# A two-layer hybrid decoder step: weights, rows and semaphore clears carried across the seams between phases, and weight splits of the dilated attention moved from GpSimd to VectorE

## The diff under test

The change has these parts.

- A phase no longer ends with the block that clears its semaphores; SyncE clears them inside the next phase, behind that phase's first loads.
- The sample phase asks for the first up and down weights of MLP 0 and for the first four tiles of its rows (`load_ahead`), into buffers that both phases share. MLP 0 keeps its rows in the old attention staging area, asks for the first weight chunk of windowed attention while it stores, and does not wait for its last stores; its first two row tiles stay in SBUF for windowed attention, whose second and third weight chunks are loaded at once into areas of their own.
- The window projection writes its normalised rows into the accumulators of MLP 1, with no store and load between, and asks for MLP 1's first weights.
- In attention VectorE makes the low parts of all three chunks; the third chunk of the next group is asked for one step earlier.

```diff
+    def clear_spent(self, sp):
+
+        if self.env["spent"]:
+            for s in self.env["spent"].given:
+                sp.sem_clear(s)
+
     def __exit__(self, *error):
-        if not error[0]:
-            with self.nc.Block() as block:
-                @block.sync
-                def _(sp):
-                    for s in self.given:
-                        sp.sem_clear(s)
-        self.stack.close()
+        if self.env["spent"]:
+            self.env["spent"].stack.close()
+        self.env["spent"] = self
         return False
...
+        given = len(cfg["x_given"])
+        xn = [t[:, :] for t in cfg["x_given"]] or [sb(f"xn{i}", [P, D])[:, :] for i in range(2)]
...
         def staged(g, c):
+            if swa:
+                own = prob[:, :, :].rearrange("p h k -> p (h k)").rearrange("p (k n) -> p k n", k=KT)
+                return (*cfg["slots"], own)[c]
             at = SLOTS[(g * NCH + c) % len(SLOTS)]
             return cfg["w"][:, :, at:at + CHUNKS[c][0]]
...
         def lo_count(g, c, half):
 
-            if c == 1:
-                return w_lo[1], 2 * g + half + 1
-            return w_lo[0], 2 * ((NCH - 1) * g + c // 2) + half + 1
+            return w_lo, 2 * (NCH * g + c) + half + 1
...
-                load_x(0)
-                for c in cfg["first_loads"]:
-                    cfg["load_chunk"](sp, 0, c, staged(0, c))
+                if swa:
+                    for ready in cfg["x_stored"]:
+                        sp.wait_ge(*ready)
+                    for c in (1, 2):
+                        cfg["load_chunk"](sp, 0, c, staged(0, c))
+                else:
+                    load_x(0)
                 load_rope(0)
                 sp.dma_start(rt_s[0:NS, :], cst("rope_s", DRAM=True)[0:NS, :]).then_inc(rt_loaded, 16)
-                load_x(1)
-                sp.wait_ge(*lo_count(0, cfg["third_after"], 1))
-                cfg["load_chunk"](sp, 0, 2, staged(0, 2))
+                if not swa:
+                    load_x(1)
+                env["sems"].clear_spent(sp)
+                if not swa:
+                    sp.wait_ge(*lo_count(0, 0, 1))
+                    cfg["load_chunk"](sp, 0, 2, staged(0, 2))
                 sp.wait_ge(*banks.full(0, "x", 1))
...
-                    if n >= 0 and n % TILES == NT and n + 1 < N:
-                        sp.wait_ge(*lo_count(n // TILES + 1, 0, 1))
-                        cfg["load_chunk"](sp, n // TILES + 1, 2, staged(n // TILES + 1, 2))
+                    if (n + 1) % TILES == NT and n + 2 < N:
+                        sp.wait_ge(*lo_count((n + 2) // TILES, 0, 1))
+                        cfg["load_chunk"](sp, (n + 2) // TILES, 2, staged((n + 2) // TILES, 2))
...
+                        if swa and n < 0:
+                            x_transposes(n + 2)
                         for c in range(1, NCH):
                             project(n + 1, c)
-                    if n + 2 < N:
+                    if n + 2 < N and not (swa and n < 0):
...
-            @block.gpsimd
-            def _(pool):
-                for g in range(len(groups)):
-                    for half, ks in enumerate(halves_of_k):
-                        pool.wait_ge(w_hi, hi_count(g, 1, half))
-                        cols = slice(COL[1], COL[1] + CHUNKS[1][0])
-                        pool.tensor_tensor(w_parts[1][:, ks, cols], staged(g, 1)[:, ks, :], w_parts[0][:, ks, cols].bitcast(F32),
-                                           ALU.subtract).then_inc(w_lo[1], 1)
-
...
                 rest_of_weights(0, 0)
                 x_rest(0)
-                rest_of_weights(0, 2)
+                rest_of_weights(0, 1)
...
                         z_out(n + 1, 0)
+                        if n < 0:
+                            if swa:
+                                x_rest(1)
+                            rest_of_weights(0, 2)
...
+                    if (n + 1) % TILES == NT and n + 2 < N:
+                        rest_of_weights((n + 2) // TILES, 1)
...
-                    sp.dma_start(xt[n % 2][0:rows_of(n), :], cfg["x"][n * P:n * P + rows_of(n), :]).then_inc(x_loaded[n % 2], 16)
+                    sp.dma_start(acc[n][0:rows_of(n), :], cfg["x"][n * P:n * P + rows_of(n), :]).then_inc(x_loaded[n % 2], 16)
...
-                def store(n):
-                    sp.wait_ge(out_ready.sem, out_ready.done(n))
-                    sp.dma_start(cfg["out"][n * P:n * P + rows_of(n), :], yn[n % 2][0:rows_of(n), :]).then_inc(stored[n % 2], 16)
...
-                    if n >= 2:
-                        store(n - 2)
+                    if n == 6:
+                        sp.wait_ge(w_lo, 4)
+                        cfg["prefetch"](sp)
...
-                for par in range(2):
-                    sp.wait_ge(stored[par], 16 * len(range(par, NTT, 2)))
...
-                    if n >= 2:
-                        dve.wait_ge(stored[n % 2], 16 * (n // 2))
                     centre_and_gain(dve, t, rows, y[0:rows, :], o, gb).then_inc(normed.sem, 1)
-                    scale_and_shift(dve, link, t, rows, rstd_ready, n, o, bb).then_inc(out_ready.sem, 1)
+                    dve.wait_ge(normed.sem, normed.done(n))
+                    scale_and_shift(dve, link, t, rows, rstd_ready, n, o, bb)
 
...
+                        sp.wait_ge(*banks.full(BD - 1, "o"))
+                        cfg["prefetch"](sp)
+                        for m in range(4):
+                            sp.wait_ge(stored[m % 2], 16 * (m // 2 + 1))
+                            cfg["load_ahead"](sp, m)
...
-                for n in range(NTT):
-                    sp.dma_start(acc[0:rows_of(n), n, :], cfg["x"][n * P:n * P + rows_of(n), :]).then_inc(x_loaded[n], 16)
-                    if n == 1:
-                        load_up(0)
-                load_dn(0)
+                for n in range(len(cfg["x_loaded"]), NTT):
+                    sp.dma_start(acc[n][0:rows_of(n), :], cfg["x"][n * P:n * P + rows_of(n), :]).then_inc(x_loaded[n], 16)
+                env["sems"].clear_spent(sp)
...
-                    sp.dma_start(cfg["out"](m), acc[0:rows_of(m), m, :]).then_inc(stored, 16)
-                sp.wait_ge(stored, 16 * NTT)
+                    sp.dma_start(cfg["out"](m), acc[m][0:rows_of(m), :]).then_inc(stored[i // 5], 16)
+                    if i == 6:
+                        sp.wait_ge(stored[0], 16 * 5)
+                        cfg["prefetch"](sp)
+                if cfg["ends"]:
+                    sp.wait_ge(stored[0], 16 * 5)
+                    sp.wait_ge(stored[1], 16 * 4)
...
+        def prefetch_mlp(layer, up_raw, dn_raw):
+            def run(sp):
+                sp.dma_start(up_raw.rearrange("p (k n) -> p k n", n=FG), a["w_up"][layer].rearrange("(k p) (j n) -> j p k n", p=P, n=FG)[0])\
+                    .then_inc(f_sems[layer][0], 16)
+                sp.dma_start(dn_raw.rearrange("p (f n) -> p f n", f=FT), a["w_down"][layer].rearrange("(j f p) n -> j p f n", p=P, f=FT)[0])\
+                    .then_inc(f_sems[layer][1], 16)
+            return run
...
+                dict(heads=HC, qw=HC * DH, kw=KVC * DH, sinks=a["sinks_c"][0:1, :], x=x_mid[1][0:SEQ, :],
+                     xs=x_mid[1][SEQ:SEQ + NS, :], w_sems=[w_sems["c"]], out_norm=True, x_given=[w_group[:, n, :] for n in range(2)],
+                     chunks=[(2 * KVC * DH, [("qk", HC * DH, KVC * DH), ("v", 0, KVC * DH)]), (512, [("qk", 0, 512)]), (512, [("qk", 512, 512)])],
+                     slots=c_slots, prefetch=None, x_stored=[(f_sems[0][2], 16 * 5), (f_sems[0][3], 16 * 4)],
...
+        keys = key_stack.enter_context(nc.sbuf_tensor("sample_keys", [P, 9, WB], F32))
+        up_raw, dn_raw = (keys[:, 4 * i:4 * i + 4, :].rearrange("p b c -> p (b c)") for i in range(2))
         sample_and_projection(nc, env, dict(
+            keys=keys, prefetch=prefetch_mlp(0, up_raw, dn_raw),
+            load_ahead=lambda sp, n: sp.dma_start(w_group[:, n, :], x_mid[0][n * P:(n + 1) * P, :]).then_inc(f0_x[n], 16),
...
+        feed_forward(0, acc=[w_group[:, n, :] for n in range(NT)], up_raw=up_raw, dn_raw=dn_raw, x_loaded=f0_x,
+                     prefetch=lambda sp: load_chunk(sp, c_slots[0], 0, "c", c_ranges, a["w_in_c"][0]))
+        key_stack.close()
+        windowed()
...
+            up_raw, dn_raw = wo[:, 0:2 * D], wo[:, 2 * D:4 * D]
             window_sample_and_projection(nc, env, dict(
                 cache=a["cache_swa_kv"][0], zs=zs_c, sinks=a["sinks_c"][0:1, :], w=wo, wo=a["w_out_c"][0], x=x_mid[1], mix=mix_c,
-                out=x_mid[2], g=a["ln1_g"][1:2, :], b=a["ln1_b"][1:2, :]))
-        feed_forward(1)
+                acc=acc, prefetch=prefetch_mlp(1, up_raw, dn_raw), g=a["ln1_g"][1:2, :], b=a["ln1_b"][1:2, :]))
+            feed_forward(1, acc=acc, up_raw=up_raw, dn_raw=dn_raw, x_loaded=[None] * (NT + 1), prefetch=lambda sp: None)
 
```

(65 more changed lines are left out.)

61 lines of the change are left out of this document (29 added, 32 removed).

## The program it belongs to

```python
def reference(x_prompt, x_sample, ...):            # xp: 1024 tokens, xs: 8 x 8 tokens, width 1024, f32
    for layer in range(2):
        if layer == 0:                             # mixer A and B
            qa, ka, va, oa, logi, logf, qb, kb, vb = ab_project(xp, w_in_ab, b_gate_ab, pos_p)   # rope on qb, kb
            h_a, state = mlstm_prompt(qa, ka, va, logi, logf)
            for g in range(3):                     # dilation 1, 4, 16; 8 heads of 64
                o, l = dilated_prompt(qb[:, :, g], kb[:, :, g], vb[:, :, g], DIL_RATES[g], 128)
                outs.append(o); lses.append(l)
            mix_p = ab_output(h_a, oa, outs, lses, w_out_ab)
            # the same for xs, with the mLSTM state and the three key/value caches
        else:                                      # mixer C, 16 query heads, 2 key/value heads, window 128
            q, k, v = c_project(xp, w_in_c, pos_p)
            o, _ = banded_attention(q, k, v, 127, sinks_c)
            mix_p = o.reshape(1, 1024, 1024) @ w_out_c
            # the same for xs, with its cache
        xp = layer_norm(ALPHA * xp + mix_p, ln1_g, ln1_b)
        xp = layer_norm(ALPHA * xp + square(relu(xp @ w_up)) @ w_down, ln2_g, ln2_b)      # 1024 x 4096 x 1024
        # xs in the same way
    return xp, xs, states, key/value tails
```

## Baseline

| | |
|---|---|
| median of 3 runs | 3377.48 us (3377.15 to 3379.41) |
| profiled execution, its own time | 3374.86 us |
| its span | 3372.9 us |
| TensorE busy, mean granted clock | 3083.4 us (91%), 0.95 |
| VectorE, ScalarE, GpSimd busy | 1557.3, 903.1, 232.7 us |

### One profiled run, no edit

The page is one execution under the profiler, slowest core; times in us unless marked ns, Lnnn a source line. Parts: engine busy times, 40 slices in busy tenths (PEclk is TensorE's granted clock), DMA queues, the critical chain, the costliest instruction groups (busy, mean ns, idle before and its releaser), DMA issues. The chain is left out here.

```text
span 3372.9 us, 46633 instructions
## 1 busy us (share of the span) xinstructions
PE 3083.4 (91%) x18199; PEld 2624.7 (78%) x18199; DVE 1557.3 (46%) x3269; ACT 903.1 (27%) x1905; POOL 232.7 (7%) x249
## 2 busy tenths in 40 slices
PE   8999699899796996999999999499796999999997
PEld 4666588688685875889999897488685998899986
DVE  1333534434434674344444446355554444444447
ACT  1222223323223342211211113244333111112113
POOL 0000000100000110101110010100000110011000
PEclk9999699899898998999999999799898999999999
DMA  6000231253587873111111011310333111011111
GB/s 207 19 19 16 63 114 56 97 175 138 185 294 254 291 259 113 51 37 38 50 50 50 25 62 47 109 43 34 137 110 106 51 50 50 25 50 50 50 38 66
DMA packets 137170, 310.05 MB, mean 92 GB/s; under 512 B 15368, under 2 KB 64712, under 8 KB 135944
## 3 DMA queue, kind: packets, MB, share of 16 engines
q1 hardware_dynamic: 137032, 308.16, 27.0%
HBM read 266.16 MB, written 97.80 MB: 108 GB/s over the span
## 5 line engine op out<-in xcount | busy, mean ns | idle before, releaser
L2459 PE MATMUL f_ps_u<-f_xT_hi,f_up_hi 128*128 128x384 f32 (+1 forms) x1536 | 506.1, 330 | 22.8 <-DVE f_up_lo L2614 12.1
L2459 PE MATMUL f_ps_u<-f_xT_hi,f_up_lo 128*128 128x384 f32 (+1 forms) x1536 | 504.4, 328 | 0.0
L2459 PE MATMUL f_ps_u<-f_xT_lo,f_up_hi 128*128 128x384 f32 (+1 forms) x1536 | 504.2, 328 | 0.0
L2642 DVE TENSOR_TENSOR f_acc<-f_acc,f_ps_d 128x512 f32<-128x512 f32 x504 | 337.3, 685 | 208.5 <-PE f_ps_d L2479 208.5
L2479 PE MATMUL f_ps_d<-f_dn_hi,f_hT_hi 128*128 128x512 f32 x1080 | 411.8, 390 | 1.3 <-DVE f_acc L2642 1.3
L2479 PE MATMUL f_ps_d<-f_dn_lo,f_hT_hi 128*128 128x512 f32 (+1 forms) x1080 | 411.6, 390 | 0.0
L2629 DVE TENSOR_TENSOR f_hT_lo<-f_h,f_hT_hi 128x384 fp32r<-128x384 f32 (+1 forms) x192 | 146.0, 761 | 560.8 <-ACT f_hT_hi L2543 557.3
L2479 PE MATMUL f_ps_d<-f_dn_hi,f_hT_lo 128*128 128x512 f32 x960 | 373.9, 389 | 0.0
L2459 PEld LDWEIGHTS f_ps_u<-f_xT_hi,f_up_hi 128*128 128x128 f32 x1536 | 291.8, 190 | 25.8 <-issue 15.0
L2459 PEld LDWEIGHTS f_ps_u<-f_xT_lo,f_up_hi 128*128 128x128 f32 x1536 | 291.7, 190 | 1.1
L2459 PEld LDWEIGHTS f_ps_u<-f_xT_hi,f_up_lo 128*128 128x128 f32 x1536 | 291.4, 190 | 0.0
(11 more groups left out here) (435 smaller groups left out, 4484.0 us busy)
## 6 DMA issues: line engine op xcount, KB each, us to landing
f_up_raw<-in_w_up SPq DMA_DIRECT2D x32, 1024.0 KB, 7.4
f_dn_raw<-in_w_down SPq DMA_DIRECT2D x30, 1024.0 KB, 4.8
w_group<-in_w_in_ab SPq DMA_DIRECT2D x9, 2048.0 KB, 15.5
out<-in_cache_dil_kv SPq DMA_DIRECT2D x8, 2016.0 KB
g_xn<-in_x_prompt SPq DMA_DIRECT2D x16, 512.0 KB, 4.3
sp_keys<-in_cache_dil_kv SPq DMA_DIRECT2D x8, 1024.0 KB, 8.1
sp_keys<-in_cache_dil_kv SPq DMA_DIRECT2D x16, 512.0 KB, 9.1
w_group<-in_cache_dil_kv SPq DMA_DIRECT2D x8, 1024.0 KB
```

Source lines behind the costliest of these rows:

```text
L2459: last = pe.matmul(ps_u[b % 3][:, 0:w], wp[:, k, f * P:(f + 1) * P], xp[:, k, t0:t0 + w], start=(k == 0 and q == 0), stop=(k == KT - 1 and ...
L2642: dve.tensor_tensor(a, a, d, ALU.add).then_inc(d_free.sem, 1)
```

## Forecast, written ahead of the run

The prediction took TensorE, 91% busy, to bound the kernel, with idle or half clock time where the change acts. Its terms, 22 + 16 + 29 + 8 = 75 us, gave 3302 us, range 3278 to 3330.

## Measured

Run time went down by 2.5%.

| | before | changed |
|---|---|---|
| median | 3377.32 us (3370.76 to 3379.41, 4 runs) | 3289.86 us (3288.40 to 3297.93, 4 runs) |
| ratio | | 0.9749, 95% interval 0.9728 to 0.9770 |
| profiled execution, its own time and span | 3374.86, 3372.9 us | 3288.40, 3286.6 us |
| TensorE busy, mean granted clock | 3083.4 us, 0.950 | 3071.8 us, 0.959 |
| GpSimd busy | 232.7 us | 195.0 us |

What follows compares the result with a forecast made beforehand.

Steps and rivals of the forecast that it cites:

- The changes of group: Between two dilation groups: GpSimd's subtraction stall goes and the third chunk arrives in time; 11 us each, 22 in all.
- the clock: TensorE's clock falls less often, giving back a few us more, set against work that merely becomes the next wait.
- Into windowed attention: Seam from MLP 0: store, clear and load go, about 8 us, plus most of 11.5 us weight wait; 16 us.
- Into the two MLPs: Seams into MLP 0 and MLP 1: shorter waits for rows and split up weights; 12 and 17 us, 29 together.
- The other seams: Three remaining seams between phases: only the semaphore clear goes, by estimate 2 to 3 us each, 8 in all.
- The strongest way to the other side: At the seams: VectorE's splits delay copies, early loads delay stores, each seam loses its gain; about 3390 us, slower 0.02.

## Review

### Why the prediction was right in its sum and wrong in its terms

The measured outcome, 3377.3 to 3289.9 us, has one kind of cause in two places: TensorE's idle time and half clock where work is handed over. Between the same multiplications in the two traces, the two changes of group inside the dilated attention gave back 34.9 us and the seams between phases with the end of the program 49.7 us. A run bears out the split: with the dilated attention alone put back, the changes of group lost all of their gain (+0.5 and +0.1 us against before), the seams kept theirs, and the kernel took 3333.1 us against 3377.2 us of the kernel before beside it.

**The changes of group: mechanism right, size too small (22 us forecast, 34.9 measured).** The prediction read that GpSimd's two subtractions, 9.88 us together, hold up VectorE's small rope operations (the rotary embedding), and TensorE behind them. With the subtraction alone put back on GpSimd, one rope operation took 4.57 us again instead of 0.28, TensorE waited 9.2 us instead of 2.2, and the two changes cost 20.1 us more. The other part, the third weight chunk asked for one step earlier, is worth as much: asked for late again, it cost 19.5 us, with a wait of 8.6 us for it at the first change. The two overlap by about 4 us. What the prediction left out is the clock. It counted 11 us of idle time at each change, and TensorE's idle time fell by 11.6 us at the first (the stall by 7.0 us and the wait for the third chunk by 5.0 us, while small gaps grew by 0.4 us) and by 13.2 us at the second. The other 10.1 us are the same multiplications done faster: they kept TensorE busy for 57.3 and 52.9 us before and for 50.6 and 49.6 us now, with a mean granted clock of 0.86 and 0.88 before and of 1.00 and 0.97 now. At 1.2 and 2.4 GHz, 0.86 over 73.1 us is some 20 us at the lower level, by estimate. The prediction gave the clock a few us and set them off against work that merely becomes the next wait; over the whole program the same multiplications took 11.6 us less, and the wait that came back at the two MLPs is 5.6 us.

The Trainium skill, in "SBUF — State Buffer", section "Who interferes with whom", says that VectorE and GpSimd share a pair of SBUF ports under an exclusive lock, and that an instruction of VectorE with two inputs in SBUF contends with one of GpSimd that reads SBUF. The trace of the kernel before agrees: GpSimd's two subtractions ended at 626.68 and 631.32 us, and VectorE's two stretched rope products, both inputs in SBUF, at 626.96 and 631.46 us, just behind each of them, while an addition with one input in PSUM took its usual 0.69 us beside the first subtraction.

**Into windowed attention: right in kind, a little too small (16 forecast, 21.5 measured).** The prediction had about 8 us from the store, the clear and the load that go, and about 8 us, most of an 11.5 us wait, from chunks that no longer follow one another. TensorE's first wait fell by 9.0 us, from 23.5 to 14.5, and the 11.5 us wait went whole; smaller waits for the low parts of rows and weights shrank too (5.9 to 4.4 and 3.5 to 2.2 us), which the prediction did not count. With the third chunk asked for only after the second was split, 9.6 us of the 21.5 went. The other 11.9 us belong to the rows kept in SBUF, the earlier loads and the second chunk's split on VectorE instead of GpSimd together; no run separates them.

**Into the two MLPs: twice too large (29 forecast, 14.7 measured).** The prediction started from 41.8 us of waits for rows and 12.1 us of waits for split up weights, and took 29 us of them. Two readings failed. First, the 12.1 us do not lie at the seams. They lie in each MLP at the second block of weights, where ScalarE and VectorE split it (at MLP 0 the wait ends 45 us behind the first up product, the first multiplication with the up weights), and they are 12.1 us in the changed kernel and also when the first weights are not early at all. Early first weights are worth 1.2 and 2.7 us. A total over the span was set down to a seam; the start time of the instruction would have shown it. Second, less waiting for rows is not all gain. Those waits fell by 10.4 us at MLP 0 and 13.3 us at MLP 1, but behind the transposes comes a chain of casts and subtractions that stays, and the wait before the first up product grew from 1.0 to 3.4 and from 0.8 to 4.0 us. From VectorE's last operation to the first up product MLP 0 took 21.7 us before and 13.1 us now. Of those 8.6 us, 2.6 are lost again in the next 20 us, where more of the up products run at the lower clock (0.52 us each instead of 0.33; the mean granted clock of these 20 us is 0.77, before it was 0.86), about 1 us had been lost just before, and 4.7 us remain. At MLP 1, where rows are neither stored nor read, 21.5 became 9.8 us, and 10.0 us remain.

**The other seams: 8 forecast, 11.3 measured, and 2.2 us more at the end of the program.** The prediction took 2 to 3 us for each clear and gave no row for it. With the clears put back into blocks of their own at the end of each phase the span grew by 15.7 us: 3.1 to 3.3 us at four seams, 1.4 us into dilated attention, 1.8 us at the end, and 0.1 us into windowed attention, where the loads have to wait for the last stores anyway. At the three seams of this term that is 7.8 us, as forecast; what the other 3.5 us are, no run shows, and untouched stretches move by as much.

**The strongest way to the other side did not come.** The prediction feared VectorE's splits in front of copies that TensorE waits for, and loads ahead of stores. At the first change VectorE's added split begins at 622.61 us, behind the copies of the transposed probabilities that TensorE needs next, and no seam came out longer than before.

So the total was close, 86 against 75 us, because a term that was too large by 14 us stood beside terms that were too small by 13, 5.5, 3 and 2 us; the last 2 us came in the mLSTM, which the change does not touch. That these misses cancel is luck. TensorE's idle time alone fell by 74.7 us, almost exactly the 75 us forecast, though not in the parts forecast; the 11.6 us on top of it are the same multiplications done faster, most of it at the changes of group.

What stays open is a stretch of the sample phase that no edit touches: between the runs it differed by up to 10 us, with granted clocks from 0.83 to 1.00 in windows of 20 us, and nothing here shows what decides it. The medians of the runs contain it.

### What to carry to other kernels

Before a total of waits is counted as gain, look up when those waits happen: the same line of the kernel can wait at the seam or far behind it. A helper engine that takes work off a busy one can cost more than it saves when the two meet at memory; the sign is a tiny operation with a long time beside the helper's. At a seam, ask for the first loads before the housekeeping, keep in SBUF what the next phase reads, and give successive chunks areas of their own; TensorE's clock can add to the idle time that this removes, as at the changes of group (10.1 us), or take some of it back, as at MLP 0 (2.6 us).

### What the runs showed of the hardware

- GpSimd's subtraction of 128 x 2048 f32 into fp32r took 4.54 to 4.63 us in the kernel before where no operation of VectorE was under way as it began, and VectorE's took 2.29 us. The Trainium skill, in "GPSIMD Engine Reference", section "3.1 Elementwise — side-by-side cycle accounting", gives 4497 and 2293 ns for an addition of 2048 f32 elements; both agree within 3%.
- In the kernel before the subtraction that came second paid, whichever engine it was on: GpSimd's took 5.24 us when it began at 621.44, 0.8 us before one of VectorE ended, and VectorE's took 2.75 us when it began at 427.56, 0.6 us before one of GpSimd ended.
- A block that only clears a phase's semaphores cost 3.1 to 3.3 us at four seams, 1.4 us at one, and 0.1 us where SyncE waited for stores before its next loads.
- Shortening TensorE's gaps gave back more than their length at the changes of group (18.3 us at the first, with 11.6 us less idle time) and less than their length at MLP 0 (4.7 us, where the first up product came 8.6 us sooner).
